# x loaded with channels on partitions, norm applied at the evictions, token halves shifted by two tokens

## The chip, the cores and the metric

The kernel runs as one program on all 8 cores of one Trainium2 chip. The time is that of the slowest core, in microseconds (us), from one launch. The cores don't exchange data: each computes 1024 of the 8192 tokens with all of the weights. PE is TensorE, PEld its weight load, DVE VectorE, ACT ScalarE, POOL GpSimd and SP SyncE.

## The reference

One hybrid decoder layer on x (4, 2048, 4096), float32. All of it is causal; a core's first two tokens need the two tokens before them (the halo), for the convolution.

```
xn = rmsnorm(x, mix_norm_g)
b, c, h, u, v = split(xn @ w_in)                 # 5 parts of 2048 channels
y_a = b * causal_dwconv3(c * h, conv_w)          # token t reads t-2, t-1, t
y_b = gelu(u) * (tril(spatial_w) @ gelu(v) + spatial_b)   # in chunks of 128 tokens
h1 = x + concat(rmsnorm(y_a), rmsnorm(y_b)) @ w_out
a = square(relu(rmsnorm(h1, mlp_norm_g) @ w_up))
out = rmsnorm(h1 + a @ w_down, final_norm_g)
```

## The kernel before

A helper class records for each engine a list of instructions in program order with the waits that reads and writes of buffers need; there is no scheduler, so each engine's order is the order of the code. Weights come in 392 pieces of 128x4096 (2 MB of f32 in HBM, cast to bf16 on the way, 1 MB in SBUF) through six slots of `WS`. `wissue` (L259 to L267) issues the next piece on GpSimd's queue; it waits until the piece six before it is used. `bank` hands out the eight PSUM banks in turn.

The stages follow each other on TensorE:

1. Prologue. x is loaded in eight tiles of 128 tokens x 4096 channels (`xload`, L324, on SP's queue, four slots). `x_stats` (L350) sums squares on ScalarE, `x_norm` (L403) scales a tile by its norm and by the gain on VectorE (the gain's rows are spread over partitions by TensorE in `gain_rows`), `x_turn` (L410) transposes it in 32 blocks on TensorE and copies it to `X`, as bf16 with channels on partitions. The halo's two tokens and the spatial weights are transposed too (`halo_turn`, `spatial_turn`). The first four tiles are half 0 (512 tokens) and are done before the first projection; the last four are half 1.
2. Conv (L481 to L572). For each of 16 channel groups j the three projections c, h, b: a group of 32 matmuls of 512 columns over the 4096 channels (`proj_group`, L494), weights as the stationary operand, tokens moving. For half 0 c and h have a halo group too, 32 matmuls of two columns (`halo_group`, L504). `conv_seq` (L247) sets the order: `NS` = 8 channel groups on half 0 alone, the same 8 on half 1 with their weights loaded again, then 8 groups on both halves with one load. The table `pro` (L558) places the load, norm and transposes of half 1's tiles behind given groups. ScalarE copies c to `hfv`; VectorE multiplies h into it, convolves (L537, L540) and multiplies b (L547); ScalarE writes `yT` and squares; VectorE adds the squares to `ssa`.
3. V and U (L575 to L666). V: tokens are the stationary operand, groups of 32 matmuls (L632), Gelu on ScalarE. U: a group as in conv, Gelu, and the spatial gate (L615).
4. w_out with residual and norm statistics (L671 to L753), w_up (L755 to L791), w_down and the last norm (L794 to L907). The MLP's norm is not applied to its input but, squared, at the w_down evictions.

```
        conv_seq = [(j, 0) for j in range(NS)] + [(j, 1) for j in range(NS)] + [(j, None) for j in range(NS, 16)]
...
        def halo_group(wv, bw):
            b, bb = bank()
            fns = []
            for kc in range(KC):
                fns.append(lambda e, kc=kc, b=b: e.matmul(
                    b[:, 0:2], lhsT=wv[:, kc * 128:(kc + 1) * 128], rhs=xv[0][:, kc, 0:2],
                    start=(kc == 0), stop=(kc == KC - 1)))
```

Of the kernel before, what the change touches and what calls it, by code (L numbers as in the profile page):

```python
# [12 lines left out]
D = 4096  # L13
# [7 lines left out]
NS = 8  # L21
# [120 lines left out]
def build_nc():  # L142
# [3 lines left out]
    xh = dt_in("xh", [2, D])  # L146
# [4 lines left out]
    mix_g = dt_in("mix_g", [D])  # L151
    mlp_g = dt_in("mlp_g", [D])
    fin_g = dt_in("fin_g", [D])
    conv_w = dt_in("conv_w", [3, CW])
    sp_w = dt_in("sp_w", [16, 128, 128])
    sp_b = dt_in("sp_b", [16, 128])
    ga_d = dt_in("ga", [CW])
    gb_d = dt_in("gb", [CW])
# [5 lines left out]
    with ExitStack() as es:  # L164
        sb = lambda n, s, d: es.enter_context(nc.sbuf_tensor(n, s, d))
        X = sb("X", [128, KC * 514 + KC * 512], BF16)
        Y = sb("Y", [128, 16384], F32)
        WS = sb("WS", [128, NW * 4096], BF16)
        TMP = sb("TMP", [128, 6160], F32)
        WmT = sb("WmT", [128, 16 * 128], BF16)  # L170
        ident_f = sb("ident_f", [128, 128], F32)
# [3 lines left out]
        convw = sb("convw", [128, 48], F32)  # L175
        gab = sb("gab", [128, 32], F32)
        hsave = sb("hsave", [128, 32], F32)
        stx = sb("stx", [128, 40], F32)
        sth = sb("sth", [128, 64], F32)
        stf = sb("stf", [128, 64], F32)  # L180
# [6 lines left out]
        def newsem():  # L187
# [3 lines left out]
        XBO = KC * 514 * 2  # L191
        xv = [X[:, 0:KC * 514].rearrange("p (c t) -> p c t", t=514),
              X[:, KC * 514:].rearrange("p (c t) -> p c t", t=512)]
        MX, MY, MW, MT = Mem(), Mem(), Mem(), Mem()

        def xtok(half, kc, t0, n):
            o = (2 if half == 0 else 0) + t0
            return xv[half][:, kc, o:o + n]
# [13 lines left out]
        def wsf(off, n):  # L212
            return WS[:, off // 2:off // 2 + 2 * n].bitcast(F32)


        B_x1 = [MX.buf("x1_%d" % t, "x1", 0 if t < 4 else XBO, XBO if t < 4 else 32768) for t in range(NTT)]
        B_x1h = MX.buf("x1h", "x1", 0, XBO)
        B_x2 = [[MX.buf("x2_%d_%d" % (h, d), "x2", 0 if h == 0 else XBO, XBO if h == 0 else 32768)
                 for d in range(8)] for h in range(2)]
# [13 lines left out]
        B_cw, B_gab, B_wm = Buf("cw"), Buf("gab"), Buf("wm")  # L233
        B_hs = [Buf("hs%d" % j) for j in range(16)]
        B_hd = [[Buf("hd%d_%d" % (t, c)) for c in range(8)] for t in range(NTT)]
# [55 lines left out]
        def flush():  # L291
            while deferred:
# [28 lines left out]
        P.dma("sp", s_one[0], lambda e: e.dma_start(out=hst, in_=xh), writes=[B_hst])
# [661 lines left out]
```

How the kernel before makes its waits and increments, by code:

```python
    def wait(self, eng, tok):  # L74
        key = (eng, id(tok.sem))
        if self.waited.get(key, 0) >= tok.val:
            return
        self.waited[key] = tok.val
        sem, val = tok.sem, tok.val
        self.q[eng].append(lambda e: e.wait_ge(sem, val))
# [30 lines left out]
    def op(self, eng, fn, reads=(), writes=(), parts=()):  # L111
        self.deps(eng, reads, writes, parts)
        self.cnt[eng] += 1
        sem = self.sems[eng]
        tok = Tok(sem, self.cnt[eng])
        self.q[eng].append(lambda e: fn(e).then_inc(sem, 1))
        self.commit(tok, reads, writes, parts)
        return tok
# [1 line left out]
    def pe(self, fns, reads=(), writes=(), parts=()):  # L120
        self.deps("pe", reads, writes, parts)
        self.cnt["pe"] += 1
        sem = self.sems["pe"]
        tok = Tok(sem, self.cnt["pe"])
        for f in fns[:-1]:
            self.q["pe"].append(f)
        last = fns[-1]
        self.q["pe"].append(lambda e: last(e).then_inc(sem, 1))
        self.commit(tok, reads, writes, parts)
        return tok
# [1 line left out]
    def dma(self, eng, dsem, fn, reads=(), writes=(), parts=()):  # L132
        self.deps(eng, reads, writes, parts)
        dsem.val += 16
        sem = dsem.sem
        tok = Tok(sem, dsem.val)
        self.q[eng].append(lambda e: fn(e).then_inc(sem, 16))
        self.commit(tok, reads, writes, parts)
        return tok
```

## Time and profile before

| what | value |
|---|---|
| median of three runs | 5906.74 us (5252.85 to 6298.42) |
| the profiled execution | 5253.29 us |
| its span, slowest core (core 6) | 5251.7 us (cores 5246.3 to 5251.7) |
| mean granted TensorE clock of that core | 0.996 |
| PE busy, share of span | 5154.1 us, 98% |
| DVE, ACT, POOL busy | 1031.0, 476.0, 210.7 us |
| DMA | 622.75 MB, mean 119 GB/s |

The span goes from the first to the last instruction of the slowest core. Busy time is the union of an engine's instructions; matmuls are pipelined, so the mean of one (379 ns) is longer than the distance between two. The granted clock is a share of TensorE's full speed. MB and GB/s count what the DMA engines write, so a weight piece counts as 1.05 MB.

### The profile page before, as it was taken

Reading aid. Unit: us, or ns where it says so; the run is one execution under the profiler, and the core shown is the slowest. Engines: PE = TensorE matmul, PEld = TensorE weight load, DVE = VectorE, ACT = ScalarE, POOL = GpSimd, SP = SyncE. Lnnn points to the kernel's source line nnn. Section 1 sums busy time; section 2 is a strip of 40 time slices with the busy share of each in tenths; the row PEclk is TensorE's granted clock in tenths of the full one; section 3 lists DMA queues with packets and bytes.
Section 4 is the critical chain, followed back from the end, with each engine's and each line's share of the span. In section 5 each row is a group of like instructions: output and inputs, shape, how many; then the busy total and the mean of one; then the engine's idle time right before and its main releaser. Section 6 shows DMA issues by size and latency. Waiting matters only on the chain.

```text
span 5251.7 us, 60999 instructions; the slowest of 8 cores (5246.3 to 5251.7 us)
## 1 busy us (share of the span) xinstructions
PE 5154.1 (98%) x24818; PEld 2381.3 (45%) x25315; DVE 1031.0 (20%) x1497; ACT 476.0 (9%) x885; POOL 210.7 (4%) x398
## 2 busy tenths in 40 slices
PE   6999999999999999999999999999999999999998
PEld 3544444444444444444444444444444444444443
DVE  3321121113333100011111111112222232222223
ACT  3200011111111000000000000000000010000003
POOL 0000000000000000000000000000000000000000
PEclk8999999999999999999999999999999999999999
DMA  8985443347666544444444464465565577655557
GB/s 184 179 152 100 75 75 67 67 74 144 147 157 140 98 93 97 94 96 95 95 96 94 97 157 98 93 160 113 112 132 110 113 171 173 133 117 109 104 117 216
DMA packets 149560, 622.75 MB, mean 119 GB/s; under 512 B 12372, under 2 KB 14500, under 8 KB 95908
## 3 DMA queue, kind: packets, MB, share of 16 engines
q0 software_dynamic: 56448, 411.07, 45.2%
q1 hardware_dynamic: 90888, 200.37, 11.9%
q10 hardware_dynamic: 1952, 7.38, 0.4%
q8 instruction: 208, 3.41, 0.3%
q14 instruction: 64, 0.52, 0.0%
HBM read 954.31 MB, written 75.50 MB: 196 GB/s over the span
## 4 chain that ended last, share of the span: by engine, by line
PE 98%; DMA 1%; issue 1%; DVE 0%; ACT 0%; POOL 0%; ACTq 0%; DVEq 0%; POOLq 0%
PE ps L778 34%; PE ps L831 34%; PE ps L498 17%; PE ps L715 8%; PE ps L632 4%; DMA Y<-sp_w 1%; PE ps L508 0%; PE ps L420 0%; PE ps L695 0%; DVE TMP L406 0%; ACT TMP L352 0%; PE ps L615 0%; DVE WS L365 0%; PE ps L601 0%; POOL Y L436 0%
## 5 line engine op out<-in xcount | busy, mean ns | idle before, releaser
L778 PE MATMUL ps<-X,WS 128*128 128x512 bf16 x8028 | 1764.6, 379 | 8.8
L831 PE MATMUL ps<-WS,Y 128*128 128x512 bf16 x8028 | 1759.8, 379 | 8.6
L778 PEld LDWEIGHTS ps<-X,WS 128*128 128x128 bf16 x8192 | 800.3, 98 | 972.6
L831 PEld LDWEIGHTS ps<-WS,Y 128*128 128x128 bf16 x8192 | 801.5, 98 | 966.7 <-issue 0.4
L498 PE MATMUL ps<-X,WS 128*128 128x512 bf16 x3995 | 888.6, 379 | 6.0 <-issue 0.2
L836 DVE SCALAR_TENSOR_TENSOR X<-ps,inv,X 128x512 f32<-128x512 f32 x512 | 383.7, 751 | 1282.6 <-PE ps L831 1253.8
L498 PEld LDWEIGHTS ps<-X,WS 128*128 128x128 bf16 x4096 | 396.4, 98 | 472.7 <-issue 1.1
L784 DVE TENSOR_TENSOR TMP<-TMP 128x512 bf16<-128x512 f32 x256 | 177.2, 692 | 1596.4 <-ACT TMP L782 1596.4
L715 PE MATMUL ps<-WS,Y 128*128 128x512 bf16 x2002 | 449.2, 379 | 2.4
L715 PEld LDWEIGHTS ps<-WS,Y 128*128 128x128 bf16 x2048 | 197.8, 98 | 226.8
L782 ACT ACTIVATE TMP<-ps 128x512 f32<-128x512 f32 x256 | 152.8, 597 | 1621.8 <-PE ps L778 1621.8
L632 PE MATMUL ps<-WS,X 128*128 128x512 bf16 x1002 | 220.7, 379 | 1.2
L842 ACT ACTIVATE ps<-X 128x512 f32<-128x512 f32 x64 | 38.3, 598 | 1695.2 <-DVE X L836 1695.2
L632 PEld LDWEIGHTS ps<-WS,X 128*128 128x128 bf16 x1024 | 100.2, 98 | 120.6
L267 POOL DMA_DIRECT2D WS<-w_up x128 | 67.5, 528 | 1710.9 <-PE ps L778 1612.1
L267 POOL DMA_DIRECT2D WS<-w_down x128 | 67.5, 531 | 1701.5 <-PE ps L831 1618.7
L722 DVE SCALAR_TENSOR_TENSOR TMP<-ps,inv,TMP 128x512 f32<-128x512 f32 x128 | 95.6, 747 | 166.8 <-PE ps L715 166.8
L267 POOL DMA_DIRECT2D WS<-w_in x104 | 56.4, 544 | 1080.2 <-PE ps L498 583.4
L526 DVE TENSOR_TENSOR TMP<-ps,TMP 128x512 f32<-128x512 f32 x32 | 22.1, 692 | 331.1 <-PE ps L498 331.1
L731 ACT ACTIVATE ps<-TMP 128x512 f32<-128x512 f32 x64 | 38.5, 602 | 403.5 <-DVE TMP L722 403.5
L620 DVE TENSOR_TENSOR TMP<-ps,biasr 128x512 f32<-128x512 f32 x32 | 21.9, 686 | 237.5 <-PE ps L615 237.5
L548 ACT ACTIVATE Y<-TMP,gab 128x512 bf16<-128x512 f32 x32 | 23.1, 722 | 425.5 <-DVE TMP L547 425.5
(96 smaller groups left out, 805.9 us busy)
## 6 DMA issues: line engine op xcount, KB each, us to landing
WS<-w_up POOLq DMA_DIRECT2D x128, 1024.0 KB, 10.0
WS<-w_down POOLq DMA_DIRECT2D x128, 1024.0 KB, 14.8
WS<-w_in POOLq DMA_DIRECT2D x104, 1024.0 KB, 9.6
Y<-a_d SPq DMA_DIRECT2D x16, 4096.0 KB, 29.5
WS<-w_out POOLq DMA_DIRECT2D x32, 1024.0 KB, 13.6
a_d<-TMP SPq DMA_DIRECT2D x128, 256.0 KB, 9.2
TMP<-x SPq DMA_DIRECT2D x64, 256.0 KB, 4.8
h_d<-TMP SPq DMA_DIRECT2D x64, 256.0 KB, 5.7
```

The lines of the kernel that those rows point to most:

```text
L267: P.dma("pool", s_w[s], lambda e, src=src, dst=dst: e.dma_start(out=dst, in_=src), writes=[B_w[s]])
L498: fns.append(lambda e, kc=kc, b=b: e.matmul(b[:], lhsT=wv[:, kc * 128:(kc + 1) * 128], rhs=xtok(half, kc, 0, H), start=(kc == 0), stop=(kc ...
L632: fns.append(lambda e, kc=kc, b=b, wv=wv, t=t: e.matmul(b[:], lhsT=xtok(t // 4, kc, (t % 4) * 128, 128), rhs=wv[:, (kc % 8) * 512:(kc % 8 ...
L715: fns.append(lambda e, cc=cc, b=b, wv=wv, t=t, half=half: e.matmul(b[:], lhsT=yT[:, half * 16 + cc, t * 128:(t + 1) * 128], rhs=wv[:, (cc ...
L722: P.op("dve", lambda e, b=b, t=t, ic=ic: e.scalar_tensor_tensor(out=un[t], in0=b[:], scalar=inv[:, ic:ic + 1], in1=un[t], op0=ALU.mult, op ...
L731: P.op("act", lambda e, t=t, dc=dc, bj=bj: e.activation(out=bj[:], in_=un[t], func=AF.Square, accum_out=sth[:, t * 8 + dc:t * 8 + dc + 1]) ...
L778: fns.append(lambda e, kc=kc, b=b, half=half, wv=wv: e.matmul(b[:], lhsT=wv[:, kc * 128:(kc + 1) * 128], rhs=xtok(half, kc, 0, H), start=( ...
L782: P.op("act", lambda e, b=b, half=half: e.activation(out=rl[half], in_=b[:], func=AF.Relu), reads=[bb], writes=[B_rl[half]])
L784: P.op("dve", lambda e, half=half, s=s: e.tensor_tensor(out=ast[s][:, half * H:(half + 1) * H], in0=rl[half], in1=rl[half], op=ALU.mult), ...
L831: fns.append(lambda e, cc=cc, b=b, wv=wv: e.matmul(b[:], lhsT=blk[:, cc, t * 128:(t + 1) * 128], rhs=wv[:, (cc % 8) * 512:(cc % 8 + 1) * 512],
L836: P.op("dve", lambda e: e.scalar_tensor_tensor(out=dst, in0=b[:], scalar=inv[:, 32 + t:33 + t], in1=dst, op0=ALU.mult, op1=ALU.add), reads ...
L842: P.op("act", lambda e: e.activation(out=bj[:], in_=dst, func=AF.Square, accum_out=stf[:, k:k + 1]), reads=[B_acc[t][c]], writes=[bbj], pa ...
```

## The change

x is handed over by the host already transposed: `xa` holds tokens -2 to 511 and `xb` tokens 512 to 1023 in eight blocks of four channel blocks (128 channels each). A block is loaded in one DMA of 1 MB (`xload`), VectorE multiplies it by the gain, which is now one scalar per partition, and writes bf16 to `X` (`x_scale`); ScalarE squares it and VectorE adds the squares per token (`x_squares`). TensorE sums them over partitions with a matrix of ones (`x_inv_sums`), so the norm stands in `invx` for each token, the same on all partitions, and its square in `inv2`. The projections run on unnormalised x; c * h gets the squared norm and the convolution's result the norm (`h_out`), V's Gelu takes the norm as its scale, u is multiplied by it before its Gelu.

For c and h half 0 is now tokens -2 to 509 (512 columns) and half 1 tokens 510 to 1023 (514 columns), done as two groups of 256 and 258 columns (`CUT`, `wide_group`); the halo groups are gone. The b projection keeps the halves 0 to 511 and 512 to 1023, and two of its columns are saved in `hsave` for half 1. The first c, h and b group take their matmuls in turns of four, behind each x block. `NS` is 11. Gains and conv weights come as one array on ScalarE's queue. The spatial weights come transposed and are loaded in the conv stage. Buffers in `TMP` and `Y` move.

```diff
-NS = 8
+NS = 11
...
+        def x_scale(h, g):
...
+            for i in range(4):
+                kc = g * 4 + i
+                P.op("dve", lambda e, i=i, kc=kc: e.tensor_scalar(
+                    out=xv[h][:, kc, XO + 512 - n:XO + 512], in0=xs[:, i, :], scalar1=g1[:, kc:kc + 1], scalar2=None,
+                    op0=ALU.mult), reads=[B_xs[s], B_par], parts=[B_x1[h][g]])
+
+        def x_squares(h, g):
...
+            for k in range(2):
+                P.op("act", lambda e, k=k: e.activation(out=sqx[k][:, 0:2 * n],
+                                                        in_=yf(XS0 + s * XSB + k * 8 * n, 2 * n), func=AF.Square),
+                     reads=[B_xs[s]], writes=[B_sqx[k]])
+                for i in range(2):
...
+                        P.op("dve", lambda e, src=src: e.tensor_tensor(out=acc_, in0=acc_, in1=src, op=ALU.add),
+                             reads=[B_sqx[k]], writes=[B_ivx[0], B_ivx[1]] if h == 0 else [B_ivx[1]])
...
+        def x_inv(h, sums):
+            bt, bbt, got = sums
+            for b, bb, lo, hi in got:
+                P.op("act", lambda e, b=b, lo=lo, hi=hi: e.activation(
+                    out=invx[:, lo:hi], in_=b[:, 0:hi - lo], func=AF.Sqrt, scale=1.0 / D, bias=EPS),
+                    reads=[bb], writes=[B_ivx[h]])
...
+            P.op("dve", lambda e: e.reciprocal(out=invx[:, lo:hi], in_=invx[:, lo:hi]),
+                 reads=[B_ivx[h]], writes=[B_ivx[h]])
+            P.op("dve", lambda e: e.tensor_tensor(out=inv2[:, lo:hi], in0=invx[:, lo:hi], in1=invx[:, lo:hi],
+                                                  op=ALU.mult), reads=[B_ivx[h]], writes=[B_iv2[h]])
...
+        CUT = [[(-2, 510)], [(510, 766), (766, 1024)]]
...
+        def wide_group(wv, bw, half):
+
+            got = []
+            for lo, hi in CUT[half]:
+                b, bb = bank()
+                P.pe(proj_mms(b, wv, half, lo, hi - lo), reads=[bw] + B_x1[half], writes=[bb])
+                got.append((b, bb, lo - half * 512 + (2 if half == 0 else 4), hi - lo))
+            return got
...
+        first = [piece() for _ in range(3)]
+        fb = [bank() for _ in range(3)]
...
+        for g in range(8):
+            x_scale(0, g)
+            for i in range(3):
+                P.pe(fm[i][4 * g:4 * g + 4], reads=[first[i][1], B_x1[0][g]], parts=[fb[i][1]])
+            x_squares(0, g)
+            if g + 4 < 8:
+                tk = xload(0, g + 4)
+                if g + 4 == 6:
+                    gate_tok = tk
+        P.wait("pool", gate_tok)
+        wissue(6)
...
+        for g in range(8):
+            pro.setdefault(7 + 3 * g, []).append(lambda g=g: gated(1, g))
+            pro.setdefault(9 + 3 * g, []).append(lambda g=g: (x_scale(1, g), x_squares(1, g)))
+        pro.setdefault(31, []).append(lambda: x_inv(1, x_inv_sums(1)))
+        pro.setdefault(66, []).append(spatial_weights)
...
-                    P.op("act", lambda e, b=b, half=half: e.activation(out=gu[half], in_=b[:],
-                                                                       func=AF.Gelu_apprx_tanh),
-                         reads=[bb], writes=[B_gu[half]])
+                    P.op("dve", lambda e, b=b, half=half: e.tensor_tensor(
+                        out=gu[half], in0=b[:], in1=invx[:, 2 + half * H:2 + half * H + H], op=ALU.mult),
+                        reads=[bb] + B_ivx, writes=[B_gu[half]])
+                    P.op("act", lambda e, half=half: e.activation(out=gu[half], in_=gu[half],
+                                                                  func=AF.Gelu_apprx_tanh), writes=[B_gu[half]])
```

TensorE's order at the start of the program, before: L385 are the gain rows, L420 the transposes of x, L374 and L449 those of the halo and the spatial weights, L498 the first c group.

```order
L385 MATMUL ps<-Y,ones_f 128x512 x8
L420 MATMUL ps<-ident_b,TMP 128x128 x32
L420 MATMUL ps<-ident_b,Y 128x128 x32
L396 MATMUL ps<-ident_f,Y 128x48
L397 MATMUL ps<-ident_f,Y 128x16
L398 MATMUL ps<-ident_f,Y 128x16
L420 MATMUL ps<-ident_b,TMP 128x128 x32
L420 MATMUL ps<-ident_b,Y 128x128 x32
L374 MATMUL ps<-ident_b,WS 128x2 x32
L449 MATMUL ps<-ident_b,Y 128x128 x16
L498 MATMUL ps<-X,WS 128x512 x32
```

And of the change: L410 are the matmuls of the projections, L360 and L367 the sums over channels.

```order
L410 MATMUL ps<-X,WS 128x512 x128
L360 MATMUL ps<-ones_f,TMP 128x1 x4
L367 MATMUL ps<-TMP,ones_f 128x512
L410 MATMUL ps<-X,WS 128x512 x896
L360 MATMUL ps<-ones_f,TMP 128x1 x4
L367 MATMUL ps<-TMP,ones_f 128x256
L367 MATMUL ps<-TMP,ones_f 128x258
L410 MATMUL ps<-X,WS 128x512 x32
L410 MATMUL ps<-X,WS 128x256 x32
L410 MATMUL ps<-X,WS 128x258 x32
```

The projections are now TensorE's first work; the first 128 matmuls are the three joint groups and the c group of channel group 1, and in half 1 each c and h group stands as 256 and 258 columns.

VectorE's order at the start, before (L356 and L360 norm statistics, L406 the scaling of a tile, L432 copies of transposed blocks):

```order
L356 TENSOR_REDUCE inv<-stx 128x1
L360 RECIPROCAL inv<-inv 128x1
L440 CAST Y<-Y 128x2048
L406 SCALAR_TENSOR_TENSOR TMP<-Y,inv 128x4096
L356 TENSOR_REDUCE inv<-stx 128x1
L360 RECIPROCAL inv<-inv 128x1
L432 COPY X<-ps 128x8x128 x2
L406 SCALAR_TENSOR_TENSOR Y<-Y,inv 128x4096
```

And of the change (L322 is the scaling by the gain, L338 and L341 add the squares):

```order
L404 MEMSET TMP 128x1024
L322 TENSOR_SCALAR X<-Y,par 128x514 x4
L338 COPY TMP<-Y 128x514
L341 TENSOR_TENSOR TMP<-TMP,Y 128x514 x3
L322 TENSOR_SCALAR X<-Y,par 128x514 x4
L341 TENSOR_TENSOR TMP<-TMP,Y 128x514 x4
L322 TENSOR_SCALAR X<-Y,par 128x514 x4
L341 TENSOR_TENSOR TMP<-TMP,Y 128x514 x4
```

The additions of a block's squares stand ahead of the next block's scaling.

## Rows read from the trace of the kernel before

**Rows 1.** The page: engine, busy us, share; the chain that ended last, by engine.
```profile
PE 5154.1 (98%) x24818; PEld 2381.3 (45%) x25315; DVE 1031.0 (20%) x1497; ACT 476.0 (9%) x885; POOL 210.7 (4%) x398
...
PE 98%; DMA 1%; issue 1%; DVE 0%; ACT 0%; POOL 0%; ACTq 0%; DVEq 0%; POOLq 0%
```

**Rows 2.** Windows: PE, PEld, DVE, ACT, POOL busy, clock, DMA share, GB/s.
```profile
20.00:40.00 20.00, 0.00 (x0) 0.00 (x0) 1.89 (x4) 7.33 (x15) 3.67 (x3) 1.00 0.58 202
...
60.00:80.00 20.00, 9.90 (x112) 9.38 (x114) 14.63 (x14) 10.97 (x18) 1.37 (x3) 0.59 0.33 72
80.00:100.00 20.00, 19.74 (x144) 9.75 (x146) 4.57 (x9) 0.75 (x2) 1.33 (x3) 0.97 0.98 154
100.00:150.00 50.00, 49.65 (x363) 25.18 (x368) 14.65 (x22) 10.38 (x19) 3.29 (x6) 1.00 1.01 190
```

**Rows 3.** PE's timeline at V and U: start us, us, line, count.
```profile
779.62 13.11 PE L632 MATMUL ps<-WS,X 128*128 128x512 bf16 x58
792.57 1.84 PE L601 MATMUL ps<-ones_f,TMP 128*128 128x1 f32 x16
794.28 41.60 PE L632 MATMUL ps<-WS,X 128*128 128x512 bf16 x188
835.71 7.11 PE L498 MATMUL ps<-X,WS 128*128 128x512 bf16 x32
```

**Rows 4.** PE's timeline in the first conv stage.
```profile
109.89 0.94 PE L508 MATMUL ps<-X,WS 128*128 128x2 bf16 x32
...
132.33 0.94 PE L508 MATMUL ps<-X,WS 128*128 128x2 bf16 x32
...
140.88 1.95 PE L420 MATMUL ps<-ident_b,TMP 128*128 128x128 bf16 x32
...
156.56 0.94 PE L508 MATMUL ps<-X,WS 128*128 128x2 bf16 x32
```

**Rows 5.** The weight loads' timeline at the first projection matmuls.
```profile
80.11 0.15 PEld L498 LDWEIGHTS ps<-X,WS 128*128 128x128 bf16 x1 [0.28 <-issue]
80.53 0.15 PEld L498 LDWEIGHTS ps<-X,WS 128*128 128x128 bf16 x1 [0.28 <-issue]
```

**Rows 6.** Groups by form: busy us, mean ns, idle us before.
```profile
L352 ACT ACTIVATE TMP<-Y 128x1024 bf16<-128x1024 f32 x24 | 25.3, 1054 | 4.9 <-DMA Y<-x 3.2
...
L547 DVE TENSOR_TENSOR TMP<-ps,TMP 128x512 f32<-128x512 f32 x32 | 22.1, 692 | 124.3 <-PE ps L498 124.3
L620 DVE TENSOR_TENSOR TMP<-ps,biasr 128x512 f32<-128x512 f32 x32 | 21.9, 686 | 237.5 <-PE ps L615 237.5
...
L537 DVE TENSOR_SCALAR TMP<-TMP,convw 128x512 f32<-128x512 f32 x32 | 15.5, 483 | 1.9 <-issue 0.2
...
L360 DVE RECIPROCAL inv<-inv 128x1 f32<-128x1 f32 x8 | 1.3, 164 | 3.2 <-ACT inv L358 3.2
...
L607 DVE RECIPROCAL inv<-inv 128x8 f32<-128x8 f32 x2 | 0.4, 204 | 18.9 <-ACT inv L605 18.9
```

**Rows 7.** DMA queues, 21 to 24 us: packets, MB, share of engines.
```profile
q1 hardware_dynamic: 69, 0.98, 88.3%
```

**Rows 8.** DMA queues, 150 to 200 us (q0: weights).
```profile
q0 software_dynamic: 885, 6.41, 75.4%
```

**Rows 9.** DMA queues, 56 to 60 us (q1: x).
```profile
q0 software_dynamic: 37, 0.30, 50.5%
q1 hardware_dynamic: 39, 0.64, 48.6%
```

**Rows 10.** The line of the x loads, L326, all eight.
```profile
DMA to landing us min/median/max: 15.0/18.5/36.1
```

**Rows 11.** Groups by form, TensorE: weight loads, gain rows.
```profile
L498 PEld LDWEIGHTS ps<-X,WS 128*128 128x128 bf16 x4096 | 396.4, 98 | 472.7 <-issue 1.1
...
L385 PE MATMUL ps<-Y,ones_f 1*128 1x512 f32 x16 | 14.0, 1064 | 5.0 <-DMA Y<-mix_g 5.0
```

**Rows 12.** DMA queues, 80 to 110 us.
```profile
q0 software_dynamic: 636, 4.69, 97.9%
```

More of the change, by code:

```diff
@@ L491, in build_nc, with x_inv_sums @@
-        for i in range(2):
-            P.op("dve", lambda e, i=i: e.memset(ssa[i], 0.0), writes=[B_ssa[i]])
+                                               channel_multiplier=1), writes=[B_idt])
+        P.op("dve", lambda e: e.tensor_copy(out=ident_b[:], in_=idt), reads=[B_idt], parts=[B_const])
+        B_ixt = [Buf("ixt%d" % h) for h in range(2)]
+        def x_inv_sums(h):
+            bt, bbt = bank()
+            P.pe([lambda e, t=t: e.matmul(bt[:, t:t + 1], lhsT=invx[:, 2 + t * 128:130 + t * 128],
+                                          rhs=ones_f[:, 0:1], start=True, stop=True)
+                  for t in range(4 * h, 4 * h + 4)], reads=B_ivx + [B_const], writes=[bbt])
+            cuts = ((0, 512),) if h == 0 else ((512, 768), (768, 1026))
+            got = []
+            for lo, hi in cuts:
+                b, bb = bank()
+                P.pe([lambda e, b=b, lo=lo, hi=hi: e.matmul(b[:, 0:hi - lo], lhsT=ones_f[:], rhs=invx[:, lo:hi],
+                                                            start=True, stop=True)],
+                     reads=[B_ivx[h], B_const], writes=[bb])
+                got.append((b, bb, lo, hi))
+            return bt, bbt, got
@@ new lines, in build_nc, with proj_mms @@
+        sq = tf(CO + 8216, 514)
+        B_sq = MT.buf("sq", "conv", CO + 8216, 2056)
+        SA = CO + 10272
+        ssa = tf(SA, 1024)
+        B_ssa = [MT.buf("ssa0", "conv", SA, 2040), MT.buf("ssa1", "conv", SA + 2040, 2056)]
+        P.op("dve", lambda e: e.memset(ssa, 0.0), writes=B_ssa)
+        CUT = [[(-2, 510)], [(510, 766), (766, 1024)]]
+        NY = (510, 514)
+        def proj_mms(b, wv, half, t0, n):
+            o = XO + t0 - half * H
+            return [lambda e, kc=kc: e.matmul(
+                b[:, 0:n], lhsT=wv[:, kc * 128:(kc + 1) * 128], rhs=xv[half][:, kc, o:o + n],
+                start=(kc == 0), stop=(kc == KC - 1)) for kc in range(KC)]
@@ new lines, in build_nc @@
+        pro = {}
+        for g in range(8):
[3 more added lines that the diff above has]
+        pro.setdefault(66, []).append(spatial_weights)
+        gi = 4
+        for n, (j, hsel) in enumerate(conv_seq):
+            if n == 0:
+                continue
+            for k in range(3):
+                if n == 1 and k == 0:
+                    continue
@@ L570, in build_nc @@
+                    for fn in pro.get(gi, ()):
+                        fn()
                     gi += 1
@@ L679, in build_nc @@
         s_g2 = [newsem() for _ in range(2)]
[L680 removed]
+        B_sth = [MZ.buf("sth%d" % t, "st", t * 32, 32) for t in range(NTT)]
         def un_load(dc, t):
@@ L717, in build_nc @@
                             rhs=wv[:, (cc % 8) * 512:(cc % 8 + 1) * 512], start=(cc == 0), stop=(cc == 15)))
-                    P.pe(fns, reads=[q[1] for q in wp] + [B_y[half * 16 + cc][t // 4] for cc in range(16)],
+                    P.pe(fns, reads=[q[1] for q in wp] + [B_y[half * 16 + cc][t // 4] for cc in range(16)]
+                         + ([B_y[cc][1] for cc in range(16)] if half == 0 and t == 3 else []),
                          writes=[bb])
```

459 lines of the change are left out of this document (179 added, 280 removed).

## The prediction

> **What bounds the kernel now.** I read the page first: TensorE is busy for 98% of the span and the chain that ended last is 98% TensorE, nearly all of it matmuls of 512 columns [rows 1]. So a microsecond counts only if it leaves TensorE's own sequence or a stretch in which TensorE waits. The stages show that there is one such stretch: from 0 to 80 us TensorE does the gain rows and the transposes of x and otherwise waits, 20 us of it without one instruction; from 80 us it is busy without a break [rows 2]. The engine's timeline then gives the price of each thing in the sequence. In the V stage 192 matmuls of 512 columns (with a few records missing) run from 794.28 to 835.71, that is 215.8 ns each and 6.905 us for a group of 32 [rows 3]. In the first conv stage the halo matmuls of one c group start at 109.89 and those of the next c group at 132.33: three groups and two halo groups in 22.44 us, so a halo group costs (22.44 - 20.72) / 2 = 0.86 us. With one x transpose in it the same distance is 156.56 - 132.33 = 24.23, so 32 transposes cost 1.79 us, 56 ns each [rows 4]. Check: 96 groups x 6.905 = 662.9, 32 halo groups 27.6, four transposes 7.2, together 697.7, against 779.62 - 80.11 = 699.5 from the first projection matmul to the V stage [rows 3, 5]; the 1.8 left are the slow first matmuls (0.42 us apart [rows 5]) and a short wait.
>
> The change touches only what lies before 779.6 us, apart from an operation per u group. My sum is therefore the new start of the V stage.
>
> **The start.** Removed: the gain rows, 128 transposes of x, the halo and spatial turns, and the wait for x to be normalised. In their place the first three groups (c, h, b of channel group 0) run together, four channel blocks at a time, as x arrives. Three things pace them.
> VectorE: for each of eight x blocks four scalings at 483 ns and four additions of squares at 692 ns [rows 6], 4.70 us, in that order on one queue; so the last scaling ends 7 x 4.70 + 1.93 = 34.8 us after the first block lands. ScalarE's two squares a block (1054 ns each [rows 6]) fit beside it.
> The DMA engines: x alone moves 0.98 MB in 3 us [rows 7], so 8.4 MB take 26 us. A weight piece (1.05 MB) costs 6.2 us of all 16 engines: 6.41 MB, 6.11 pieces, in 75.4% of 50 us [rows 8]. Three pieces and x are 26 + 19 = 45 us, from about 2 us on: x complete at 47 to 48.
> TensorE: its queue is in order, so the third piece is needed for block 0 already. Where both queues have work the engines give each about half of the time [rows 9]; three pieces and the four x blocks that may be in flight are 32 us, so the third piece lands near 33 us. Then 88 of 96 matmuls are left: 19 us, plus some 3 if the first run at the slow spacing, so 54 at the earliest.
> When the first x block lands I can only bound: half a load of before, whose fastest took 15.0 us to land [rows 10], so 9 to 17 us. With 12, VectorE ends its scaling at 47 if no later block is late. With the weight queue's rows longer than x's (2 MB loads of 16 KB rows become 1 MB loads of 8 KB rows) x may get less than half, and the second and third block come late: then the end is near 59. I take 57 us for the end of the three groups, from 50 (x ahead of the weights) to 65 (x starved until 33 us, and VectorE's eight blocks after that).
> The bursts may also run at the lower clock. In 60 to 80 us TensorE worked 9.9 us in bursts with waits between, and its granted clock was 0.59, near the 1.2 GHz level; after the steady start at 80 it was 0.97, then 1.00 [rows 2]. After 33 us the backlog keeps it busy, so I count 3 us.
> The Trainium skill (TensorE: Matmul & The Clock Gate, "HAM oscillation — how this bites in real kernels") says that bursts of matmuls between waits for loads each begin slow again; by it all 88 would run at the 0.42 us of the first ones, 37 us instead of 19, and the three groups would end near 70, 13 us above my value. The transposes of before agree with it, the backlog here speaks against it.
>
> **The conv stages.** 93 groups of the 96 remain after the first three: 93 x 6.905 = 642.2 us.
> Removed: 32 halo groups, 27.6 us, and four x transposes, 7.2 us; both lie in TensorE's sequence, so both go whole.
> Added on TensorE: in half 1 each c and h group is cut in 256 and 258 columns. From 56 ns at 128 columns and 215.8 at 512 [rows 3, 4] a matmul costs 0.416 ns a column and 2.8 ns; 64 of 257 columns cost 7.03 us against 6.905, and 32 such groups 3.9 us. The 56 ns were matmuls with a new weight load each, so I take the 1024 extra loads as hidden. The bounds are 3.9 us and, if every extra load were exposed, 1024 x 27 ns (a halo matmul with its load, 0.86 / 32) = 28 us or 1024 x 98 ns (a load's mean record [rows 11]) = 100 us.
> The sums over channels for the norm: per half four f32 products of one column, half of the eight that take 792.57 to 794.28 [rows 3], 0.9 us, and 512 columns of f32, which the gain rows price at 14.0 / 8 = 1.75 us [rows 11]. Together 2.6 us, twice: 5.2.
> Added elsewhere: a multiplication by the squared norm and one by the norm in each conv group triple, 1.4 us of VectorE; the scaling and squares of half 1, 4.7 us every three groups. With the old work that is some 10.5 us in 20.7 us of TensorE, hidden; eight banks give several groups of room. The reciprocal of 512 columns is not in the trace: 0.7 us by an addition of the same shape, 3 us by the step from 164 ns at one column to 204 at eight [rows 6]; I take 3, and hide it behind the two groups that follow before a bank of the first three is needed again; uncovered it would be 3 us. In the u groups one multiplication (692 ns) on VectorE, which in L620 alone waits 237 us for TensorE [rows 6]: nothing; uncovered, 32 x 0.69 = 22 us.
> Weights: eleven instead of eight channel groups are read twice, nine pieces more. Per three groups TensorE takes 20.7 us; three pieces 18.6, and beside the half-1 x another 3.3. So for eight triples the engines fall back by 1.2 us each, some 10 us, from a lead of 7 to 9 us that I estimate at the first x block (pieces 3 to 5 are released when x block 6 has landed, near 44 us, and land from 53 on, needed from 57 on). I take 2 us of waiting; from 0 at 6.0 us a piece to 12 at the 6.6 us of 80 to 110 us (4.69 MB in 97.9% of 30 us [rows 12]).
>
> **Sum.** V stage at 57 + 642.2 + 3.9 + 5.2 + 2 = 710.3 instead of 779.6: 69.3 us earlier. 5251.7 - 69.3 = 5182.4 of span, and with the 1.6 us that the execution's 5253.3 us has around its span, 5184 us. The median shown, 5906.7, is far above that execution, whose time is that of the fastest of the three runs (5252.9); the sum says what the change does to that one: -1.3%.
>
> **Rivals.**
> Exposed weight loads: at 257 columns the next load no longer hides. For it: a load's mean record is 98 ns, near the 110 ns of such a matmul. Against: the 56 ns transposes. At 27 ns a load 24 us are lost, 5208; at 98 ns 96 us, 5280, slower than before; it ends slower from (69.3 + 3.9) us / 1024 = 71 ns a load on. The Trainium skill (same page, "Part 3: Packing small matmuls — row/col tiling") says that a load overlaps running matmuls only when its row group differs, which these do not; the trace disagrees, since the transposes' loads do not show.
> A longer start: the bursts run at the lower clock, or x gets a third of the engines beside the weights instead of half. For it: 0.59 in the bursts of 60 to 80 us [rows 2], and x rows half as long as before. Against: the backlog, and that only three pieces compete. The first gives 33 + 37 = 70 us and 5197; the second 9.6 us a block (a third of 0.98 MB in 3 us), 12 + 7 x 9.6 + 1.9 + 2.6 = 84 us and 5211.
> The weight stream as the bound: where x flows beside the weights a piece takes half of the engines (50.5% in 56 to 60 us [rows 9]), 12.4 us. For it: in half 0 of the new order every third group issues an x block, and from 80 us on the engines are full [rows 2]. Against: a block is done after 6.6 us at half rate, and the weights then have all. If x stood beside all 30 pieces of half 0, TensorE would wait 30 x 5.5 = 165 us: 5347, slower than before; it decides from 69 / 30 = 2.3 us a piece, 9.2 us on.
> A better start: 50 us and no waiting, 5175.
>
> **How the numbers follow.** Forecast 0.63, exposed loads 0.10 (most of it at the small price), longer start 0.13, weight stream 0.05, better start 0.09. The range runs from 5168, just below the better start, to 5216, just above the longer start and the cheap form of exposed loads; what is left out is the two dear forms and shifts beyond the bounds, some 0.15. A measurement of this kernel tells about 2% from no change, so 5148 to 5358 is no difference: faster than that needs 34 us that no row offers, 0.06; slower needs the weight stream at its worst or a second fault, 0.04.
>
> **What would show it.** Right: the three joint groups done at 50 to 65 us, a half-1 c group of 7.0 us in two cuts of 3.5, no matmuls of two columns, the V stage near 710, and from there 4472 us to the end as before. Wrong: weight loads that stand between matmuls in half 1; TensorE waiting on the weight queue's DMA between 80 and 330 us; a VectorE that waits for x after 40 us; or a difference that arises behind the V stage, which nothing here foresees.

## The result and the profile after

| what | before | after |
|---|---|---|
| the runs timed beside each other | 5252.85, 5252.93, 5906.74, 6298.42 us | 5184.29, 5185.33, 5253.08, 6108.59 us |
| ratio, with its 95% interval | | 0.987 [0.9828, 0.9913] |
| the profiled execution's span, slowest core | 5251.7 us | 5182.5 us (core 4; cores 5174.5 to 5182.5) |
| V stage begins on that core | 779.62 us | 711.66 us |

In some executions of either kernel the cores of one die show a lower clock and a longer time; the ratio and every reading below leave those cores out. So the kernel is 1.3% shorter, less than the 2% that a measurement of it can tell from no change, and the two executions of 5184.29 and 5185.33 us lie on the 5184 forecast. The median of the four times, 5219.2 us, lies 3 us above the range.

The page of the kernel after, engines and chain, answers to [rows 1]. DMA has 2% of the chain, where it had 1%: what ends last begins with x and the weights being loaded.

```profile
PE 5122.7 (99%) x25014; PEld 2430.8 (47%) x25014; DVE 1118.4 (22%) x1706; ACT 453.5 (9%) x820; POOL 216.1 (4%) x407
...
PE 97%; DMA 2%; DVE 0%; ACT 0%; issue 0%; ACTq 0%; SPq 0%; DVEq 0%; POOLq 0%
```

The windows of the kernel after, columns as in [rows 2]:

```profile
0.00:40.00 40.00, 5.64 (x13) 1.60 (x14) 16.50 (x33) 9.32 (x9) 2.24 (x8) 1.00 0.92 218
40.00:80.00 40.00, 38.97 (x176) 17.46 (x175) 28.38 (x48) 10.21 (x12) 4.26 (x8) 1.00 0.95 191
80.00:330.00 250.00, 249.15 (x1346) 131.03 (x1345) 108.32 (x197) 39.88 (x60) 19.97 (x36) 1.00 1.01 188
330.00:600.00 270.00, 270.00 (x1911) 185.77 (x1910) 76.50 (x139) 25.74 (x50) 19.28 (x32) 1.00 0.78 137
```

TensorE is idle for 34 us of the first 40 and for 1 us of the next 40; before, it was idle or in bursts until 80. The column to look at is the last but one: the DMA engines are full from the start to 330 us, that is through the whole of half 0, and have room only later, in half 1.

TensorE's timeline of the kernel after on core 4; its first rows are the whole start, the last one is the V stage as in [rows 3]:

```profile
19.38 1.87 PE L410 MATMUL ps<-X,WS 128*128 128x512 bf16 x4 [19.38 <-DMA WS<-w_in]
29.37 1.86 PE L410 MATMUL ps<-X,WS 128*128 128x512 bf16 x4 [8.13 <-DMA WS<-w_in]
38.09 19.03 PE L410 MATMUL ps<-X,WS 128*128 128x512 bf16 x76 [6.86 <-DMA WS<-w_in]
58.16 9.67 PE L410 MATMUL ps<-X,WS 128*128 128x512 bf16 x44 [1.03 <-DVE X L322]
67.66 0.95 PE L360 MATMUL ps<-ones_f,TMP 128*128 128x1 f32 x8
...
256.73 7.07 PE L410 MATMUL ps<-X,WS 128*128 128x512 bf16 x32 [0.52 <-DMA WS<-w_in]
263.64 0.95 PE L360 MATMUL ps<-ones_f,TMP 128*128 128x1 f32 x8
...
265.89 34.38 PE L410 MATMUL ps<-X,WS 128*128 128x512 bf16 x250 [0.32 <-PE ps L367]
...
711.66 13.98 PE L608 MATMUL ps<-WS,X 128*128 128x512 bf16 x64
```

The bracket is the idle time ahead of a row and what ended it. The three joint groups' weight pieces landed at 19.4, 29.4 and 38.1 us. One more group of 32 stands between the joint groups and the sums, so the joint groups ended at 67.66 - 6.9 = 60.8. The wait at 256.73, half a microsecond, is the only one for weights between there and the V stage on this core. From the V stage to the end the trace has 4470.8 us (5182.5 - 711.7), before 4472.1 (5251.7 - 779.62): as foreseen, behind the V stage the time is the same within 1.3 us.

VectorE's timeline, the scalings of the eight x blocks of half 0 and the reciprocal:

```profile
8.98 1.68 DVE L322 TENSOR_SCALAR X<-Y,par 128x514 bf16<-128x514 f32 x4 [3.99 <-DMA par<-parms]
19.05 1.68 DVE L322 TENSOR_SCALAR X<-Y,par 128x514 bf16<-128x514 f32 x4 [4.97 <-DMA Y<-xa]
29.16 1.68 DVE L322 TENSOR_SCALAR X<-Y,par 128x514 bf16<-128x514 f32 x4 [5.43 <-DMA Y<-xa]
37.87 1.76 DVE L322 TENSOR_SCALAR X<-Y,par 128x514 bf16<-128x514 f32 x4 [4.03 <-DMA Y<-xa]
42.55 1.67 DVE L322 TENSOR_SCALAR X<-Y,par 128x514 bf16<-128x514 f32 x4
...
56.33 1.68 DVE L322 TENSOR_SCALAR X<-Y,par 128x514 bf16<-128x514 f32 x4
...
70.42 3.35 DVE L382 RECIPROCAL TMP<-TMP 128x512 f32<-128x512 f32 x1 [9.30 <-ACT inv L379]
```

Blocks 1 to 3 came 9 to 10 us apart, each beside a weight piece; from block 4 on VectorE never waited again and took 4.6 us a block. So the last scaling ended at 58.0, and the 12 matmuls of the last block (2.6 us) make the 60.8 of TensorE's rows.

### The profile page after: what moved, and what is told of

It is laid out like the page before. It is cut to its first block, busy times and chain, and to the rows that moved or that the text cites. A ratio compares the mean times of both kernels' runs of the same rounds, so it can differ in the third digit from the quotient of the medians.

```text
span 5182.5 us, 61169 instructions; the slowest of 8 cores (5174.5 to 5182.5 us)
## 1 busy us (share of the span) xinstructions
PE 5122.7 (99%) x25014; PEld 2430.8 (47%) x25014; DVE 1118.4 (22%) x1706; ACT 453.5 (9%) x820; POOL 216.1 (4%) x407
## 4 chain that ended last, share of the span: by engine, by line
PE 97%; DMA 2%; DVE 0%; ACT 0%; issue 0%; ACTq 0%; SPq 0%; DVEq 0%; POOLq 0%
PE ps L758 34%; PE ps L811 34%; PE ps L410 16%; PE ps L694 9%; PE ps L608 4%; DMA Y<-xa 1%; DMA WS<-w_in 1%; DMA X<-h_d 1%; PE ps L674 0%; PE ps L591 0%; ACT Y L332 0%; DVE X L322 0%; DVE TMP L341 0%; PE ps L576 0%; PE ps L367 0%
## 5 line engine op out<-in xcount | busy, mean ns | idle before, releaser
L758 PE MATMUL ps<-X,WS 128*128 128x512 bf16 x8192 | 1770.0, 379 | 0.0
L758 PEld LDWEIGHTS ps<-X,WS 128*128 128x128 bf16 x8192 | 801.9, 98 | 967.6 <-issue 2.3
L410 PE MATMUL ps<-X,WS 128*128 128x512 bf16 (+2 forms) x5120 | 898.5, 337 | 36.2 <-DMA WS<-w_in 34.9
L410 PEld LDWEIGHTS ps<-X,WS 128*128 128x128 bf16 x5120 | 497.7, 98 | 423.6 <-issue 44.3
L475 ACT ACTIVATE Y<-TMP,par 128x510 bf16<-128x510 f32 (+1 forms) x32 | 23.1, 721 | 420.7 <-DVE hsave L469 228.4
L443 DVE TENSOR_TENSOR TMP<-ps,TMP 128x512 f32<-128x512 f32 (+2 forms) x48 | 24.7, 515 | 143.2 <-PE ps L410 142.4
```

Of the source, the lines that this page charges most:

```text
L410: return [lambda e, kc=kc: e.matmul(b[:, 0:n], lhsT=wv[:, kc * 128:(kc + 1) * 128], rhs=xv[half][:, kc, o:o + n], start=(kc == 0), stop=(k ...
L758: fns.append(lambda e, kc=kc, b=b, half=half, wv=wv: e.matmul(b[:], lhsT=wv[:, kc * 128:(kc + 1) * 128], rhs=xtok(half, kc, 0, H), start=( ...
```

## The experiments

All spans are those of the slowest core; "V" is the start of the V stage, a mean over the cores unless a core is named. In the kernel after it is 711.0.

**The halves and the halo.** Half 0 is again tokens 0 to 511 with halo groups, and half 1 is not cut; all else is as after. The sums for the norm overwrite the bank in which channel group 0's h stands, so that group's values are others; no instruction is left out.

```diff
-        CUT = [[(-2, 510)], [(510, 766), (766, 1024)]]
+        CUT = [[(0, 512), (-2, 0)], [(512, 1024)]]
...
```

> The change with the old token halves: half 0 is tokens 0 to 511 with halo groups of two columns for c and h, half 1 is 512 columns in one group. Theory (halo groups lie whole in TensorE's sequence at 0.86 us, a cut costs 0.11 us a group): the V stage starts at 711.7 + 32 x 0.86 - 32 x 0.11 = about 735.5 us, the span is 5206. Rival (half 0 is bound by the weight stream, so the 22 halo groups there fill waits that would come anyway): only the ten groups after half 0 count, less the cuts, 5188.

Span 5219.8 us. TensorE's waits up to 800 us, and V, on the slowest core (1):

```profile
PE ps L410 <- DMA WS<-w_in: 35.2, 3, 19.5
PE ps L410 <- DVE TMP L464: 11.4, 1, 11.4
...
746.11 13.98 PE L602 MATMUL ps<-WS,X 128*128 128x512 bf16 x64
```

11.4 of the added time is a wait that this version alone has: with two more banks in use, TensorE needs one that VectorE empties only after the reciprocal. The mean V is 745.5; 745.5 - 11.4 - 711.0 = 23.1 us remain, where 27.6 of halo groups less 3.4 of the cut (below) make 24.2. So the halo's price was right. The wait is also the one place at which the reciprocal of 512 columns, 3.35 us here against the 3 taken, is not covered.

**The cut in half 1.** Each c and h group of half 1 is cut in four instead of two (128 to 130 columns), and in a second version in eight (64 to 66).

```diff
-                P.pe(proj_mms(b, wv, half, lo, hi - lo), reads=[bw] + B_x1[half], writes=[bb])
...
+                q = (hi - lo) // 2 if half == 1 else hi - lo
+                for p0 in range(lo, lo + 2 * q if half == 1 else hi, q):
...
```

> Each c and h group of half 1 in four cuts of 128 and 130 columns: 128 matmuls a group. With eight cuts TensorE stood 50 us in waits that no engine or semaphore explains, up to 4 us each, and the instruction queue's packets were 2.6 times as many. Theory (a cut costs 2.8 ns a matmul, and the waits at eight cuts come from fetching four times as many instructions as the engine can be fed with): no such waits at half that rate, +64 x 2.8 ns x 32 = 6 us, V at 717. Rival (exposed weight loads from 128 columns down): 27 ns a matmul, +55 us.

> Each c and h group of half 1 in eight cuts of 64 to 66 columns instead of two of 256 and 258: 256 matmuls a group instead of 64. Theory (a load hides behind 64 columns, since halo matmuls with their loads came 27 ns apart; a matmul costs 0.416 ns a column and 2.8 ns): 192 x 2.8 = 0.54 us a group more, 32 groups, +17 us, span about 5200. Rival (loads of small matmuls are exposed, 27 ns each): 192 x 27 = 5.2 us a group, +166 us.

Cut in four: span 5194.9 us, V 718.3, that is +7.4 where the columns' price gives +6 and exposed loads +55: the loads stay hidden at 128 columns. Cut in eight: span 5303.8 us; on core 4, whose granted clock is 1.00 up to the cut groups, 5267.4 us and V at 799.4, +88: neither theory. Core 4 of it: TensorE's waits up to 800 us, two rows of TensorE's timeline, the window from 274 to 600 us (columns as above) and its queue of instructions, the last below also in the kernel after:

```profile
PE ps L428 <- issue: 50.7, 26, 3.2
...
316.92 3.90 PE L428 MATMUL ps<-X,WS 128*128 128x64 bf16 x127 [1.31 <-issue]
...
344.19 3.89 PE L428 MATMUL ps<-X,WS 128*128 128x64 bf16 x127 [1.65 <-issue]
...
274.00:600.00 326.00, 275.26 (x6182) 224.91 (x6178) 65.67 (x122) 23.26 (x47) 19.00 (x34) 0.94 0.68 124
...
q8 instruction: 49, 0.80, 1.0%
```
```profile
q8 instruction: 19, 0.31, 0.4%
```

50.7 us are waits in which TensorE waited for nothing the profile shows, while more than twice the bytes of instructions were fetched. That TensorE's instructions come too slowly there is a reading, not shown; for it speaks that 127 matmuls, or twice as many, often lie between two of these waits. But these waits are not weight loads standing between matmuls, and neither the kernel after nor the cut in four has them. Most of the rest goes with the clock: 0.94 in this stretch, where the kernel after has 1.00, makes an estimate of 326 x 0.06 = 20 us, and the columns' price is 17; together 88.

**The weights' lead.** Each x block of half 1 is loaded twice: 8 MB more on the DMA engines in half 0, nothing else.

```diff
...
+            P.dma("sp", s_x2[s2], lambda e: e.dma_start(out=yf(XS0 + s2 * XSB, 4 * 512), in_=xb_d[g]),
+                  writes=[B_xs[s2]])
```

> Each half-1 block of x is loaded once more, into a free slot, so the DMA engines get 26 us of work more in the half-0 stage. Theory (the weights' lead over TensorE is used up by the end of half 0: 0.5 us of waiting there, landing times up to 36 us where 34.5 are to be had): all of it becomes waiting of TensorE for weight pieces, V at 733 to 738, span about 5207. Rival (the lead is several us, or blocks of x only take what the weights leave): under 5 us.

Span 5208.0 us, V 733.4 to 736.1 over the cores, 24 us later: 3 us a block, what a block takes of all engines [rows 7]. TensorE's timeline and a window (columns as above) of core 7:

```profile
141.41 15.62 PE L411 MATMUL ps<-X,WS 128*128 128x512 bf16 x64 [2.43 <-DMA WS<-w_in]
...
182.69 22.37 PE L411 MATMUL ps<-X,WS 128*128 128x512 bf16 x96 [2.40 <-DMA WS<-w_in]
206.13 7.07 PE L411 MATMUL ps<-X,WS 128*128 128x512 bf16 x32 [1.07 <-DMA WS<-w_in]
...
182.00:206.00 24.00, 22.37 (x96) 9.60 (x96) 8.49 (x16) 2.85 (x5) 1.46 (x3) 0.93 1.03 210
```

Every byte more counts in full: the stream of weights has no lead left to give. And not all of the loss stands as waits: 96 matmuls behind the wait at 182 took 22.4 us, where 64 in 13.98 us (the V stage) and 32 in 6.9 make 20.9, in a stretch with a granted clock of 0.93.

**Eight groups instead of eleven on half 0.**

```diff
-NS = 11
+NS = 8
...
-            pro.setdefault(7 + 3 * g, []).append(lambda g=g: gated(1, g))
+            pro.setdefault(5 + 2 * g, []).append(lambda g=g: gated(1, g))
...
```

> Eight channel groups on half 0 alone instead of eleven; half 1's x blocks come every two groups instead of every three. Theory (weight stream): two groups take 13.8 us of TensorE, two pieces and a block 12.4 + 3.3 of the engines, so it falls back 1.9 us a block, 15 us over eight, where eleven groups fell back 10 and had none left: some 5 us of waiting for weights near the end of half 0, span about 5187. Rival (eleven groups are there for the buffers only): 5182 as with eleven, with no waits.

Span 5194.2 us, V 718.5: the nine pieces that eleven groups load again are worth 7.5 us. With eight, x for half 1 has only 24 groups to arrive in instead of 33. TensorE's waits on the slowest core (6); for weights the kernel after has 34.9 us in 4 waits on its own:

```profile
PE ps L410 <- DMA WS<-w_in: 40.2, 6, 19.5
PE ps L410 <- DVE X L322: 2.6, 2, 1.3
...
```

**The start, first attempts.** The additions of a block's squares go behind the next block's scaling (`adds_late`); the same with only a quarter of each half-1 x block loaded, so that three quarters of x are missing in half 1 (`adds_late_light`); the first with weight pieces 3 to 5 released at x block 4 instead of 6 (`gate4`).

```diff
...
+            if g > 0:
+                sq_adds(0, g - 1, 0)
+                sq_adds(0, g - 1, 1)
+            x_squares(0, g, late=True)
...
```

> In half 0 the additions of a block's squares stand behind the next block's scaling on VectorE; nothing else moves. Theory (the end of the three joint groups is set by VectorE's queue, which works without a break from the fourth block's landing on; the rest of half 0 by the weight stream, whose lead is used up at its end): the last scaling and the end of the three groups come 3.1 us earlier, near 57.7 us; TensorE's waits for weights in half 0 grow by 2 to 3 us, and the V stage stays within 1 us of the 709.6 to 712.3 that the eight cores of the change show. Rival (the weights have room): V 3.1 us earlier, about 708 over the cores.

> As adds_late, and of each half-1 block of x only one of four channel blocks is loaded (the others keep what stood in the slot, so half 1 is computed from wrong x). Theory (weight stream): without 20 us of DMA work in half 0 the waits there go, and the 3.1 us show: V at 707 to 709, span about 5179. Rival (the start's gain is lost to something else, such as the clock after the waits of the start): V stays near 711.

> As adds_late, and weight pieces 3 to 5 are released when x block 4 has landed instead of block 6; the engines were busy only 54% from 48 to 53 us. Theory: 2 to 3 us more of lead for the weights, so the earlier start shows: three groups done near 58, V about 708.5 over the cores, span about 5179.5, 3 us below the change. Rival (x blocks 5 to 7 then share the engines with weights and land late): VectorE waits for x, three groups end at 61 or later, no gain.

Spans 5184.2, 5181.7 and 5185.9 us; V 712.0, 710.8 and 715.7; the last has a ratio to the kernel before of 0.988 [0.986, 0.9899]. The first did not do what it was to: VectorE's last scaling in `adds_late` starts later, not earlier,

```profile
57.48 1.68 DVE L322 TENSOR_SCALAR X<-Y,par 128x514 bf16<-128x514 f32 x4
```

since the additions of block 2, which stood in idle time, now follow block 3's scaling. So the light version could not show a gain of the start either. In `gate4` the pieces took the engines from the last x block, in VectorE's timeline of core 6, and the sums begin at 72.8 us in the mean, 5.2 later than in the kernel after:

```profile
59.71 1.68 DVE L322 TENSOR_SCALAR X<-Y,par 128x514 bf16<-128x514 f32 x4 [2.52 <-DMA Y<-xa]
```

**The start, taken apart.** The additions of blocks 4 to 7 go behind the scaling of block 7 (`scale_first`); with it TensorE takes c and h of blocks 0 to 2 before b of these blocks, so that fewer matmuls stand behind the third piece (`scale_first_pe`); the same with a quarter of each half-1 x block loaded, three quarters of x again missing in half 1 (`scale_first_pe_light`); and `scale_first_pe` with pieces 3 to 5 released at x block 5 (`scale_first_pe_gate5`).

```diff
-            for i in range(3):
-                P.pe(fm[i][4 * g:4 * g + 4], reads=[first[i][1], B_x1[0][g]], parts=[fb[i][1]])
-            x_squares(0, g)
+            todo = [(0, g), (1, g)] + ([] if g < 2 else [(2, k) for k in range(3)] if g == 2 else [(2, g)])
+            for i, k in todo:
+                P.pe(fm[i][4 * k:4 * k + 4], reads=[first[i][1], B_x1[0][k]], parts=[fb[i][1]])
+            if g < 4:
+                x_squares(0, g)
+            if g == 7:
+                for k in range(4, 8):
+                    x_squares(0, k)
```

> Edit: the additions of squares for x blocks 4 to 7 stand behind the scaling of block 7 on VectorE, so the last scaling waits only for its block (landed near 38 to 39 us) and not for three blocks' additions (it ended at 58.0 us before). Theory A (VectorE's chain and the third weight piece, landed at 38.1 us, set the end of the joint groups almost together): TensorE then becomes the limit, 12 slow matmuls of 0.43 us and 76 of 0.216 us from 38.1 us = 59.6 us instead of 60.75; the V stage begins about 1 us earlier, near 710 us on the mean core. Rival B (VectorE's chain alone holds the start): the joint groups end near 55 us and V begins near 705 us. Rival C (the sums over channels now wait for the late additions): the TensorE wait ahead of the sums grows from below 1 us to 5 us or more and V begins no earlier than 711 us.

> Edit: as scale_first, and TensorE takes the c and h matmuls of x blocks 0, 1 and 2 before the b matmuls of these blocks, so that the wait for the third weight piece (38.1 us) holds back fewer matmuls. Theory A: 72 instead of 88 matmuls are left when the third piece has landed, 12 of them slow: 5.1 + 60 x 0.216 = 18.1 us, joint groups end near 56.2 us, 4.5 us earlier; since the weight stream of half 0 has no lead left (a piece lands 28 us in the median, at most 36 us, after its issue and is needed after 34.5), most of this comes back as waits for weights: V begins near 708 to 710 us, span 5180 to 5182, ratio to the kernel before 0.986 to 0.987. Rival B (the weight stream has lead enough): V near 706.5 us, span near 5178. Rival C: the joint groups' end does not move (another limit, such as x block 7), V at 711.

> Edit: as scale_first_pe, and of each x block of half 1 only a quarter is loaded, so half 1 computes on wrong x; TensorE, VectorE and ScalarE have the same instructions. Theory A (the weight stream takes back what the start gains): waits for weights in half 0 vanish and V begins near 706.5 to 707 us, 2 to 3 us before scale_first_pe. Rival B (the stream had lead enough): the same as scale_first_pe within 0.5 us. Rival C (something else takes the gain back): V stays near 710 to 711 us without any wait of TensorE for weights.

> Edit: as scale_first_pe, and weight pieces 3 to 5 are released when x block 5 has landed instead of x block 6. Theory (the stream of weights out of memory decides: in scale_first_pe the DMA engines were half idle between 48 and 53 us and piece 3 then held up the fourth group on half of the cores): the gap closes, piece 3 no longer holds TensorE up, the sums begin near 64 to 65 us on all cores and the waits for weights behind them shrink by what the earlier release gave, up to 3 us: V begins near 708.5 us on the mean core (711.0 in scale_first_pe). Rival (the engines have no room: x blocks 6 and 7 come later by what the pieces take, as when the release stood at block 4): VectorE and TensorE wait for x near 50 to 57 us, V at 711 us or later.

Means over the eight cores (of the light version cores 4 to 7), from TensorE's timeline of each:

| kernel | sums begin | first group behind the sums to V | V | span |
|---|---|---|---|---|
| after | 67.6 | 641.6 | 711.0 | 5182.5 |
| scale_first | 66.5 | 642.9 | 711.2 | 5186.0 |
| scale_first_pe | 66.2 | 643.1 | 711.0 | 5182.9 |
| scale_first_pe_light | 66.3 | 641.1 | 709.2 | 5179.7 on core 4 |
| scale_first_pe_gate5 | 66.8 | 642.8 | 712.0 | 5183.4 |

The middle column is the finding. It has a floor, 641.13 us, which four cores of the kernel after, two of scale_first, the light version and all eight cores of adds_late_light and gate4 meet within 0.01. Core 0 of the kernel after shows what it is made of, 28 groups, the second sums and 64 groups, 32 of them cut:

```profile
68.63 193.71 PE L410 MATMUL ps<-X,WS 128*128 128x512 bf16 x878
262.18 0.95 PE L360 MATMUL ps<-ones_f,TMP 128*128 128x1 f32 x8
...
263.94 445.99 PE L410 MATMUL ps<-X,WS 128*128 128x512 bf16 x3044
709.76 13.98 PE L608 MATMUL ps<-WS,X 128*128 128x512 bf16 x63
```

What is above the floor in the kernel after and in scale_first is, to 0.3 us, idle time of TensorE, nearly all of it waits for weights or for an x block of half 1 still to be scaled. scale_first starts 1.1 us earlier, just as the theory of two limits side by side had it, and loses 1.3 again in such waits.

scale_first_pe gains more, 3.5 to 4.3 us, on half of the cores, and V comes 1.1 to 2.6 us earlier there than on the same cores of the kernel after; on the other half a late fourth piece takes the gain at once, as on core 0:

```profile
59.13 8.76 PE L410 MATMUL ps<-X,WS 128*128 128x512 bf16 x31 [2.76 <-DMA WS<-w_in]
```

Nor are weights all that takes from the first half. Cores 1 and 2 lose 3.0 and 2.6 us to waits, most of them for weights and x; cores 4 and 6 lose 1.9 and 1.7 us to something else. TensorE waits there for VectorE, whose late additions now stand ahead of the sums, and the first matmuls behind the sums are 0.43 us apart. Core 4 has no wait at all behind its sums, but 104 matmuls in 24.30 us instead of 22.6, and in the window (columns as above) a granted clock of 0.83:

```profile
64.21 1.02 PE L360 MATMUL ps<-ones_f,TMP 128*128 128x1 f32 x8 [1.74 <-DVE X L390]
...
66.06 24.30 PE L410 MATMUL ps<-X,WS 128*128 128x512 bf16 x104
...
709.05 13.98 PE L613 MATMUL ps<-WS,X 128*128 128x512 bf16 x64
...
60.00:70.00 10.00, 8.26 (x33) 3.69 (x32) 6.54 (x8) 3.10 (x6) 0.53 (x1) 0.83 1.01 158
```

With the x of half 1 cut to a quarter the floor is met and V comes earlier by what the start gains, 1.8 us in the mean of cores 4 to 7 and on core 5 by 2.9 us (710.37 in the kernel after):

```profile
64.48 1.02 PE L361 MATMUL ps<-ones_f,TMP 128*128 128x1 f32 x8 [1.31 <-DVE X L391]
...
707.44 13.98 PE L614 MATMUL ps<-WS,X 128*128 128x512 bf16 x64
```

An earlier release of the pieces ends the waits for weights behind the sums on seven of eight cores, and still V is at 712.0: TensorE now waits 1.2 to 2.9 us on every core for VectorE's additions ahead of the sums, and on those seven cores slow matmuls behind them (granted clock 0.83 to 0.92 in the 10 us that follow) cost 0.8 to 1.7 us; on four of them the sums themselves take up to 3.6 us for 1.75. So what takes back the earlier start is not one thing: it is the stream of weights and x, VectorE's additions and, behind the wait for these, the clock. The shortest times of scale_first_pe, 5184.77 and 5185.24 us, are those of the kernel after (5184.29 and 5185.33). No version tried beats it.

## Where the prediction failed, and what of it held

The time as it was stated failed: the median of the four runs, 5219.2 us, lies outside 5168 to 5216. The step that failed is the one from the sum to the range. The range's ends were built from the terms of the profiled execution alone, while the time is a median of runs. The sum noted that the median before, 5906.7, lay far above the execution that it was made against (5253.3), and then put the distance between the two at nothing for the kernel after. Measured, it is 5219.2 - 5184.3 = 34.9 us, where the range leaves 32 above the forecast. The four times are 5184.29, 5185.33, 5253.08 and 6108.59 us, so that the median missed by 3 us and not by hundreds is chance.

The mechanism held. For the execution that the sum was made against, 5184.29 us met 5184; that it met it so exactly is luck, since errors of several terms cancel. By the prediction's own terms, on core 4:

| term | forecast | measured |
|---|---|---|
| the three joint groups end | 57 | 60.8 |
| 93 groups | 642.2 | 642.9 (28 in 262.18 - 68.63 = 193.55 on core 0) |
| cut in half 1 | 3.9 | 3.4 |
| sums for the norm, both halves | 5.2 | 1.75 + 1.76 = 3.5 |
| waits for weights | 2 | 0.7 |
| a short wait behind the second sums | 0 | 0.5 |
| V begins | 710.3 | 711.7 |

The measured terms make 711.8. The waits are a little longer than the idle time in the rows (0.52 and 0.32), because a matmul's record ends some 0.17 us after the next one can start: in the floor's rows 445.99 us stand for a distance of 445.82.

- **The start** is the term of the sum that was mis-sized most, by 3.8 us. The forecast had the first x block at 12 us and a block every 4.7 us after it; it landed at 9, and blocks 1 to 3 came 9 to 10 us apart because each shared the engines with a weight piece. That is the variant the text priced at 59. The third piece was put at 33 us and landed at 38.1. The price of VectorE's eight steps was right (4.6 us for 4.7), and so was its place as what ends last. scale_first showed that TensorE, from the third piece on, is only 1.1 us behind VectorE in this: two limits within a microsecond, so that neither alone gives much. Two numbers of the text don't follow from its own parts: 33 + 19 + 3 is 55, not 54 "at the earliest", and eight blocks behind an x starved until 33 us end near 33 + 34.8 + 2.6 = 70, not 65.
- **The slow first matmuls** were taken as 3 us. After the wait for the third piece twelve weight loads stand 0.43 us apart, up to 43.14 us, and then full speed: 12 x (0.43 - 0.216) = 2.6 us. The Trainium skill (TensorE: Matmul & The Clock Gate, "HAM oscillation — how this bites in real kernels") has each burst behind a wait for a load begin slow again, which the prediction put at 13 us. The trace agrees with that for those twelve and with the backlog for the other 76.
- **Halo groups and transposes** went whole: 23.1 us of the halo measured for 24.2, and the sum above leaves nothing over for the transposes, which no run tested alone.
- **The cut**: in half 1 the copies of c begin 297.50 - 276.55 = 20.95 us apart, in half 0 194.09 - 173.35 = 20.74; 0.21 us for two cut groups, 3.4 us for 32. The floor's rows give the same, 445.82 - 64 x 193.55 / 28 = 3.4. (The forecast's own price, in each group 2.8 ns for 32 more matmuls and 0.416 ns for 32 x 2 more columns, makes 3.7, not 3.9.) The rival of exposed weight loads fell with this, and again with the cut in four.

```profile
173.35 0.59 ACT L431 COPY TMP<-ps 128x512 f32<-128x512 f32 x1 [4.81 <-PE ps L410]
...
194.09 0.58 ACT L431 COPY TMP<-ps 128x512 f32<-128x512 f32 x1 [4.81 <-PE ps L410]
...
276.55 0.37 ACT L431 COPY TMP<-ps 128x256 f32<-128x256 f32 x1 [1.46 <-PE ps L410]
...
297.50 0.37 ACT L431 COPY TMP<-ps 128x256 f32<-128x256 f32 x1 [1.12 <-PE ps L410]
```

- **The sums** were 1.7 us cheaper: four f32 products of one column and one of 512 (two matmuls each in the trace) took 1.75 us together, where the gain rows' price had given 2.6.
- **Weights**: 0.7 us of waits for the 2 forecast, and the start that came 3.8 us later goes with it: scale_first, 1.1 us earlier, paid 1.3 more in waits for weights and x. So the rival of a weight stream as the bound stayed away, but by nothing: x_twice lost 3 us for each block. Two signs of error that the text had named did show, without deciding the time: TensorE waited for weights once between 80 and 330 us, and VectorE waited for x after 40 us, but only for the blocks of half 1, of which TensorE has need later:

```profile
DVE X L322 <- DMA Y<-xb: 34.7, 8, 4.7
```

What stays open: what feeds TensorE in the cut in eight, and what decides whether the clock falls behind a wait of some 1.2 us.

## What to carry to other kernels

Price a change from the sequence of the engine that is the bound, term by term, and test the small terms together: halo, cut, sums and start here each came out within 4 us of their rows' prices. Where a start ends, ask for two limits, not one: an edit that advances one of them gains only the distance to the next, here 1.1 us, and behind that a memory stream without lead, or the clock behind a wait that the edit itself makes, takes it back. State a range for the number that will be measured: where it is a median of runs that scatter, the range needs a term for the scatter. A stream that shows almost no waits can still be the bound; loading one thing twice shows it at once, and loading less shows what the other engines could do.

## What the runs showed of the hardware that was not expected

- A wait of some 2 us for a load in the middle of dense work costs more than itself: in the run with x loaded twice, three stretches behind such waits had a granted clock of 0.91 to 0.93, and 96 matmuls took 22.4 us instead of 20.9. After 0.5 us in the kernel after, nothing of it is seen. At 1.22 us ahead of the sums both are seen: core 6 of scale_first_pe lost 1.7 us behind it, core 4 of the version with the release at block 5 at most 0.2, so the length of the wait alone does not decide it.
- The slow matmuls at 38 to 43 us, twice as far apart as later ones (0.43 to 0.216 us), stand in windows whose granted clock is 1.00: in this trace the spacing tells it and the clock column does not.

```profile
38.48 0.15 PEld L410 LDWEIGHTS ps<-X,WS 128*128 128x128 bf16 x1 [0.28 <-issue]
38.90 0.15 PEld L410 LDWEIGHTS ps<-X,WS 128*128 128x128 bf16 x1 [0.28 <-issue]
...
43.14 1.83 PEld L410 LDWEIGHTS ps<-X,WS 128*128 128x128 bf16 x9 [0.25 <-issue]
```
